# The place of the score maximum in VectorE's order, in the attention of a hybrid encoder layer

## The diff under test

VectorE's program for a scores entry of the plan has a new order: maximum of the first map of step s, normalising of step s-1, and, in a differential step, maximum of the second map of step s. The helper takes the maps as an argument. The other engines' programs are as before.

```diff
-            def maxima(s):
+            def maxima(s, maps):
                 group, kind, pair, parity, tile = STEPS[s]
                 n = P * len(key_tiles(kind, tile))
-                for m in range(2 if kind == "diff" else 1):
+                for m in maps:
                     item = item_of[("s", s, m)]
                     dve.wait_ge(wide_full, item + 1)
...
                 if kind == "scores":
                     if what == FOX_LOG_AT:
                         fox_log()
+                    maxima(what, (0,))
                     if what:
                         normalise(what - 1)
-                    maxima(what)
+                    if STEPS[what][1] == "diff":
+                        maxima(what, (1,))
                     if what == FOX_LOG_AT + 1:
                         fox_log_end()
```

## The program it belongs to

```python
# differential attention: two score maps of each head, 128-query blocks
s1 = einsum('bhqd,bhkd->bhqk', q1b, k1) * scale
s2 = einsum('bhqd,bhkd->bhqk', q2b, k2) * scale
p1 = softmax(where(mask, s1, -inf)); p2 = softmax(where(mask, s2, -inf))
o  = einsum('bhqk,bhkd->bhqd', p1 - lam * p2, v)

# sliding window with sinks: one map of at most 256 keys
m = maximum(sc.max(-1), snk); e = exp(sc - m)
p = e / (e.sum(-1) + exp(snk - m)); o = p @ v

# FoX (forgetting attention): one map, a bias from cumulated log gates, causal
p = softmax(where(mask, qb @ k.T * scale + cq - cum, -inf)); o = p @ v
```

## The kernel as it stood

| | |
|---|---|
| median of 3 runs | 2053.88 us (2051.0 to 2056.42) |
| the profiled execution | 2053.66 us, span 2051.9 us, mean granted TensorE clock 0.977 |
| busy over the span | PE 1903.6 us (93%), DVE 1109.4 (54%), ACT 820.2 (40%), POOL 457.3 (22%) |
| score maxima, L1657 | 128 of them, 84.1 us, between 170.9 and 621.1 us |
| idle time of VectorE before L1657 | 176.6 us, ended by the scores (PE L892) |
| from 210 to 250 us (differential steps of many tiles) | PE busy 39.63 us of 40, DVE 26.43, ACT 17.62 |
| from 560 to 625 us (FoX steps) | PE busy 62.92 us of 65, DVE 34.82, ACT 32.25 |

### Profiler output for the unedited kernel

How to read it: one execution, slowest core, us unless ns; L and a number is a source line. 1 busy time by engine, 2 the same in 40 slices (tenths; PEclk the granted TensorE clock), 3 DMA queues, 4 the chain that set the end, 5 groups by cost and what they waited for, 6 DMA issues and landing times.

```text
span 2051.9 us, 27752 instructions
## 1 busy us (share of the span) xinstructions
PE 1903.6 (93%) x8296; PEld 1259.2 (61%) x8297; DVE 1109.4 (54%) x1905; ACT 820.2 (40%) x1396; POOL 457.3 (22%) x395
## 2 busy tenths in 40 slices
PE   6999989997998999998998989999999999999991
PEld 3464647564564447886574446777776777777771
DVE  4794525234353215104331747777777777777764
ACT  3014323233354011215302125656665666666654
POOL 4600000101001221000003302333333343334330
PEclk9999999999999999999999999999999999999996
DMA  5310000000024003303202258989999999999975
GB/s 187 103 41 21 1 21 21 1 1 1 1 103 164 31 31 103 103 1 109 82 1 99 104 222 297 342 305 333 312 352 319 353 313 352 315 320 330 322 216 199
DMA packets 100731, 334.91 MB, mean 163 GB/s; under 512 B 20519, under 2 KB 50331, under 8 KB 75712
## 3 DMA queue, kind: packets, MB, share of 16 engines
q1 hardware_dynamic: 76592, 278.20, 36.1%
q0 software_dynamic: 21888, 51.58, 10.4%
q10 hardware_dynamic: 2192, 4.32, 0.5%
HBM read 301.38 MB, written 60.82 MB: 177 GB/s over the span
## 4 chain that ended last, share of the span: by engine, by line
PE 62%; DMA 23%; DVE 5%; ACT 5%; issue 4%; POOLq 0%; SPq 0%; POOL 0%; DVEq 0%; ACTq 0%
DMA acc<-arena,idx_out 22%; PE psum L832 14%; PE psum L1174 7%; PE psum L986 5%; PE psum L1194 4%; PE psum L1033 4%; PE psum L888 4%; PE psum L861 3%; PE psum L1084 3%; PE psum L920 3%; PE psum L805 3%; PE psum L1022 3%; PE psum L1063 2%; PE psum L1077 1%; PE psum L1161 1%
## 5 line engine op out<-in xcount | busy, mean ns | idle before, releaser
L1961 DVE TENSOR_TENSOR gu_lo<-gu_w,gu_hi 128x1024 fp32r<-128x1024 f32 x296 | 343.0, 1220 | 147.2 <-ACT gu_hi L1507 147.2
L1507 ACT CAST gu_hi<-gu_w 128x1024 fp32r<-128x1024 f32 x296 | 288.9, 1059 | 7.5 <-issue 7.5
L832 PE MATMUL psum<-arena 128*128 128x512 f32 (+1 forms) x640 | 281.7, 600 | 8.3 <-issue 3.2
L1194 PE MATMUL psum<-arena 128*128 128x512 f32 x592 | 273.7, 605 | 1.2 <-ACT arena L1534 1.2
L1174 PE MATMUL psum<-gu_hi,xgT_hi 128*128 128x512 f32 x592 | 237.7, 401 | 1.1 <-DVE xgT_lo L1951 1.1
L1174 PE MATMUL psum<-gu_hi,xgT_lo 128*128 128x512 f32 x592 | 231.7, 391 | 0.0
L1174 PE MATMUL psum<-gu_lo,xgT_hi 128*128 128x512 f32 x592 | 231.2, 391 | 0.0
L777 POOL DMA_INDIRECT acc<-arena,idx_out x74 | 131.1, 1772 | 395.3 <-DMA acc<-arena,idx_out 345.5
L832 PEld LDWEIGHTS psum<-arena 128*128 128x128 f32 (+1 forms) x640 | 119.9, 189 | 160.8 <-issue 158.3
L1541 ACT COPY arena<-psum 128x1024 f32<-128x1024 f32 x74 | 75.1, 1015 | 267.6 <-PE psum L1194 172.3
L1657 DVE TENSOR_REDUCE negm<-psum 128x1 f32<-128x256 f32 (+7 forms) x128 | 84.1, 672 | 176.6 <-PE psum L892 176.5
(11 more groups left out here) (270 smaller groups left out, 2832.3 us busy)
## 6 DMA issues: line engine op xcount, KB each, us to landing
gu_w<-in_exp_wg SPq DMA_DIRECT2D x65, 1024.0 KB, 8.2
gu_w<-in_exp_wu SPq DMA_DIRECT2D x65, 1024.0 KB, 8.7
arena<-in_exp_wd SPq DMA_DIRECT2D x65, 1024.0 KB, 9.5
h_res<-arena SPq DMA_DIRECT2D x16, 512.0 KB, 2.6
arena<-h_res SPq DMA_DIRECT2D x16, 512.0 KB, 7.4
arena<-in_xkv SPq DMA_DIRECT2D x8, 1024.0 KB, 7.6
arena<-in_w_in SPq DMA_DIRECT2D x12, 512.0 KB, 6.8
arena<-in_x SPq DMA_DIRECT2D x8, 512.0 KB, 7.2
```

The costliest lines, as they stand in the source:

```text
L832: mm = nc.tensor.matmul(dst[0:m, HALF * half:HALF * half + HALF], w[:, k, c0:c0 + m], hT[:, k, HALF * half:HALF * half + HALF], start=(k = ...
L1194: mm = nc.tensor.matmul(wide[1][:, HALF * c:HALF * c + HALF], hT_exp[:, b, k, :], wd_w[b][:, k, HALF * c:HALF * c + HALF], start=(k == 0), ...
L1507: nc.scalar.copy(gu_hi[b][:, q // 2, U * (q % 2):U * (q % 2) + U], gu_w[b][:, q // 2, U * (q % 2):U * (q % 2) + U]).then_inc(gu_rounded, 1)
L1961: nc.vector.tensor_tensor(gu_lo[b][:, q // 2, cols_q], gu_w[b][:, q // 2, cols_q], gu_hi[b][:, q // 2, cols_q].bitcast(F32), ALU.subtract) ...
```

## A guess before measuring

The prediction took TensorE to limit most attention steps. FoX, differential and sliding-window losses of 35 us together, less some 6 us hidden by projections, left 29 us more: 2082 us, range 2066 to 2098.

## Measured

The edit cost 1.2% of the run time.

The changed kernel takes 2076.59 us (median of 4 runs, 2074.27 to 2078.68); the kernel before, timed beside it, 2052.44 us. The ratio is 1.0115 with a 95% interval from 1.0094 to 1.0136: slower by about 24 us. The profiled execution took 2077.75 us, with a span of 2075.9 us and a mean granted TensorE clock of 0.975.

A forecast was written before the change was run, and what follows sets the result against it.

The forecast's parts named there:

- TensorE limits, and the old order kept normalising ahead of it: Attention, about 171 to 621 us: TensorE limits most steps; VectorE normalises half a step ahead, so transposes never wait.
- The FoX step loses 0.75 us: FoX step: normalising waits for the next scores and their maximum, so transposes begin at 600.5 instead of 599.77, 0.75 us more.
- 0.55 us over 32 steps: FoX steps: estimated mean loss of 0.55 us in each of 32, before what projections hide.
- Differential steps lose 0.2 us, 6.4 us together: Differential steps: estimated mean loss of 0.2 us over 32, with second-map scores and values hiding more of the loop.
- Sliding-window steps lose 0.35 us: Sliding-window steps: estimated mean loss of 0.35 us in each of 32.
- projections hide 6 us: Twelve projections between the attention steps: each hides the loop for a step or more, some 6 us off the loss.
- The sum: Whole kernel: 35 us lost in the three kinds of step, some 6 us hidden by projections, leaving 29 us.
- The way to the other side: Exponential-normalising-maximum loop limits steps instead; saving 0.2 us in 60 steps gives 2042 us; faster by over 0.3%: chance 0.06.

## Afterwards

### Why the prediction was right, and where its terms were off

The main cause of the 24 us is a closed loop of one step. With the maximum of step s ahead of normalising step s-1, normalising waits for the scores of step s; these stand on TensorE behind the transposes of step s-2, which wait for the normalising before. Each step then takes transposes, scores, maximum and normalising in a row. In a FoX step of 5 tiles that is 3.30 us, where two such steps were 2.75 us apart before. With TensorE's order changed in the sliding-window and FoX steps (one map of scores each) to scores, values of three steps back, transposes, so that the transposes no longer stand between normalising and the next scores, the kernel with the changed order on VectorE took 2038.61 us (0.9937 of the kernel before), and the same step 2.53 us. The same TensorE order with the old order on VectorE took 2043.9 us. So the changed order of VectorE cost 24 us with one order of TensorE and was 5 us ahead with the other: the time is lost by the loop, and not by the maximum's place as such. For the differential steps, whose loop no run opened, this rests on their trace: 20 waits of TensorE for normalising there, 8.3 us together, where there were 2 of 0.8 us.

*TensorE limits, and the old order kept normalising ahead of it.* Right for the FoX and long differential steps. In the sliding-window steps it was only half so: before, they took 2.15 us with TensorE waiting for ScalarE's copy for 0.61 us in each (the row below, of the kernel before), because exponential, normalising and maximum formed a loop of their own (the other rows: two exponentials 2.15 us apart, with normalising and maximum between them). With TensorE's order changed and VectorE's old one most such steps still took 2.15 us, so that TensorE's order did not set them. The changed order of VectorE removed that loop and put one of 2.35 us in its place. With both orders changed, most such steps take 1.4 to 1.6 us.

```profile
488.38 0.46 ACT L1332 ACTIVATE arena<-psum,negm 128x256 f32<-128x256 f32 x1
...
488.96 0.16 DVE L1682 TENSOR_TENSOR rsum<-sums 128x1 f32<-128x1 f32 x1 [0.67 <-ACT arena L1332]
...
489.33 0.62 PE L920 MATMUL psum<-arena 128*64 128x128 f32 x4 [0.61 <-ACT arena L1351]
489.35 0.35 DVE L1685 TENSOR_SCALAR arena<-arena,rsum 128x256 f32<-128x256 f32 x1
...
489.62 0.42 DVE L1657 TENSOR_REDUCE negm<-psum 128x1 f32<-128x256 f32 x1
...
490.53 0.45 ACT L1332 ACTIVATE arena<-psum,negm 128x256 f32<-128x256 f32 x1
```

*The FoX step loses 0.75 us.* The mechanism was right and the size too large. From the start of the maximum to the transposes of 5 tiles the forecast had 0.82 + 0.75 + 0.1 = 1.67 us; measured 1.54 us, since the reciprocal began 0.08 us before the maximum's row ended and the hand-over to TensorE was 0.06 us, not 0.1. The other half of the loop, from the transposes to the next maximum, took 1.83 us, as before (1.84). The step so loses 0.63 us at these transposes and 0.55 us from one maximum of 5 tiles to the next, whose loop holds a shorter normalising of 4 tiles. Over the last fifteen FoX steps the loss is 49.8 - 42.5 = 7.3 us, 0.49 us each. Over the sixteen before them, with two projections among them, it is 80.9 - 76.5 = 4.4 us; here the kernel before lost 1.8 us by the clock in one of the projections, which took 15.83 us against 14.00 after. Together that is 11.7 us, or 13.5 without this, where the forecast had 0.55 us over 32 steps, 17.6 us, before the projections: this is the term that was mis-sized most.

*Differential steps lose 0.2 us, 6.4 us together.* With the change in these steps alone the kernel took 2062.14 us, 7 us more than before, but the agreement is partly luck. In the trace of the changed kernel these steps lost 3.9 us, and in that run 1.7 us more went to a projection at the lower clock. Steps of 7 tiles lost 0.37 us each, where 0.35 was forecast. Around the four projections among these steps the changed kernel gained: from the 18th differential step's maximum to the 26th's it took 82.9 us, where the kernel before took 85.2.

*Sliding-window steps lose 0.35 us, and projections hide 6 us.* The undisturbed step went from 2.15 to 2.35 us, a loss of 0.2 us and not 0.35. The sliding-window steps still lost 9.3 us together, near the 11.2 us of the forecast, but some 6 us of them lie in stretches at the lower clock (under *Clock*), which the prediction did not have. The projections hid the loop in some places only. A step with a projection in it kept its time in six of the twelve cases to 0.15 us or better (8.66 us before and after in one, 15.99 and 15.97 in another). In three others a pair of steps took 8.39 + 2.15 us before and 8.66 + 2.35 us after, 0.47 us more, so the step with the projection lost as much as the other. There the transposes of step s-2 start at once after the projection, but those of s-1 still wait for scores, maximum and normalising.

*The sum.* 29 us were forecast, 24 came. The errors above partly cancel, and some 4 to 5 us came by the clock and not by the loop, so the total is nearer than its terms; that much of it is luck.

*The way to the other side.* The prediction named one: an earlier exponential might save time instead. The saving is real but could not be had with this order of TensorE: the changed VectorE order was ahead of the old one, 2038.61 against 2043.9 us, only where the loop was open.

*Clock.* A part of the difference between the two traces is not the loop's own. In both kernels the granted clock falls for some microseconds, but in different places. The changed kernel, busy time of each engine by stretch (PE, PEld, DVE, ACT, POOL, then the granted clock):

```profile
480.00:490.00 10.00, 6.42 (x40) 4.31 (x40) 6.51 (x23) 4.47 (x16) 0.00 (x0) 1.00 0.00 0
491.00:501.00 10.00, 8.00 (x31) 5.32 (x32) 4.82 (x22) 4.10 (x15) 0.00 (x0) 0.59 0.01 2
```

The mean of 0.59 means mostly the lower level of 1.2 GHz. The three sliding-window steps in it took 3.12 us instead of 2.35, 2.3 us together. Two more places show it on one and the same group of matmuls, a projection (L832) and the cumulation of the gates (L936), each time the kernel before and then the changed one:

```profile
386.84 14.00 PE L832 MATMUL psum<-arena 128*128 128x512 f32 x32
390.15 15.70 PE L832 MATMUL psum<-arena 128*128 128x512 f32 x32
457.02 8.04 PE L936 MATMUL psum<-arena,gb 128*128 128x512 f32 x24
463.63 10.63 PE L936 MATMUL psum<-arena,gb 128*128 128x512 f32 x24
```

That is 1.7 and 2.6 us. The kernel before has such a stretch at the first FoX steps; by stretch, and then the projection in it:

```profile
495.00:505.00 10.00, 6.40 (x36) 4.35 (x34) 6.71 (x20) 3.95 (x16) 7.33 (x6) 0.82 0.00 0
```

```profile
504.60 15.83 PE L832 MATMUL psum<-arena 128*128 128x512 f32 x32
```

This projection took 14.00 us in the changed kernel, so 1.8 us go back. Together, 2.3 + 1.7 + 2.6 - 1.8, the clock adds somewhat under 5 us to the 25 between these two traces, an estimate from these rows. It does not explain the loss: runs with the same mean granted clock of 0.977 took 2049.9 to 2053.7 us with the kernel before and 2074.3 us with the changed one. That the change moved the stretches of lower clock, and did not merely meet them, was not tested.

TensorE's busy time grew by 5.7 us while the kernel lost 24, and its share hardly moved, from 93% to 92%. The Trainium skill, page "Perfetto Trace Analysis", section "Identifying the Most-Contended Engine", warns that the matmul busy share is not a good measure of how near the roofline a kernel is; this trace agrees: in the stretch at 0.59 above, 31 matmuls filled 8.00 us of 10, where at the full clock 40 filled 6.42 us. What showed the loss was the idle time ahead of one group, 36.0 us before and 67.9 us after ahead of the transposes. The same page of the Trainium skill, section "Optimization Strategy", advises to take the gaps of the limiting engine and find what would end them; here 37.2 us of them were ended by the last operation of normalising (28.9 us by L1685, 8.3 us by L1677).

### What to carry to other kernels

Before an operation is moved ahead of another in an engine's order, follow what it waits for: if that wait leads, through another engine's program order, back to the result of the operation it overtakes, a loop of one step is closed, and its length (here 3.30 us against 2.75) is the new step time. Orders of two engines have to be moved together: the same change on VectorE made the kernel 1.15% slower with one order of TensorE; with another it did no harm, and that kernel was 0.6% faster than the one at the start. And keep something between a matmul whose result another engine must copy and the matmul that needs the copy: taking the scores out from between them cost 0.71 us in a step of 4 tiles, and 2.7% of the kernel together with what the clock took.

### What the runs showed of the hardware

With the scores moved ahead of the transposes on TensorE, so that transposes and values stood back to back, the sliding-window steps fell to the lower clock for a long stretch. The kernel with this order and the changed order of VectorE, by stretch:

```profile
495.00:509.00 14.00, 10.07 (x62) 6.72 (x62) 9.38 (x34) 6.65 (x26) 0.00 (x0) 1.00 0.01 1
510.00:543.00 33.00, 26.46 (x95) 16.91 (x96) 13.15 (x54) 10.24 (x41) 7.62 (x7) 0.52 0.00 0
```

For 33 us the mean was 0.52, the level of 1.2 GHz nearly throughout, and the steps took 3.49 us instead of 2.2. With VectorE's old order the same swap gave the same: a mean of 0.50 from 511 to 544 us, and steps of 3.49 us. TensorE was busy for 72% of the stretch before it fell. Here a step order that leaves gaps on TensorE in many short steps cost more by the clock (1.3 us a step) than by the gaps. Why it held for so long in this order and not in the others was not tested. The other kernels of this case had it for 3 to 10 us at a time in the attention.
